# The dt tile ahead of the first SSD tile, and the softplus of dt in two pieces

**Profiler page.** One profiled execution on the slowest core, in us unless ns is written; L12 is line 12 of the kernel. 1 busy time (PEld: TensorE's weight loads), 2 busy tenths in 40 slices (PEclk: granted clock), 3 DMA queues, 4 the chain that ended last, 5 costly groups with the idle time before them and its releaser, 6 DMA issues.

```text
span 860.8 us, 15224 instructions; the slowest of 8 cores (855.2 to 860.8 us)
## 1 busy us (share of the span) xinstructions
PE 838.4 (97%) x5981; PEld 785.8 (91%) x5981; DVE 675.8 (79%) x994; ACT 505.1 (59%) x768; POOL 213.4 (25%) x159
## 2 busy tenths in 40 slices
PE   7999999999999999999999999999999999999996
PEld 7999999999999999999899997899999998677764
DVE  5998889897879885468999998846555579998886
ACT  6744444433344343446685868885556568687765
POOL 0022423333332334300000000167666640100000
PEclk9999999999999999999899999999999999999999
DMA  8623524334322415534644346654222237999994
GB/s 223 194 88 81 142 67 125 93 87 103 107 90 70 138 36 159 174 99 147 191 129 150 120 123 196 192 176 122 74 85 89 75 100 213 330 332 329 333 321 168
DMA packets 39238, 130.63 MB, mean 152 GB/s; under 512 B 4224, under 2 KB 6016, under 8 KB 39040
## 3 DMA queue, kind: packets, MB, share of 16 engines
q1 hardware_dynamic: 39024, 129.39, 49.5%
q10 hardware_dynamic: 144, 0.27, 0.1%
HBM read 129.12 MB, written 0.52 MB: 151 GB/s over the span
## 4 chain that ended last, share of the span: by engine, by line
PE 76%; DMA 10%; DVE 8%; ACT 4%; issue 2%; SPq 0%; ACTq 0%; DVEq 0%
PE slot L682 41%; PE slot L776 14%; DMA raw<-w_all 10%; PE aux L776 6%; DVE wlo L1458 4%; PE slot L798 4%; ACT whi L1058 2%; PE slot L692 2%; PE aux L692 1%; PE aux L858 1%; PE aux L972 1%; DVE ca L1675 1%; PE aux L827 1%; PE aux L1019 0%; PE aux L992 0%
## 5 line engine op out<-in xcount | busy, mean ns | idle before, releaser
L1058 ACT ACTIVATE whi<-raw 128x1024 fp32r<-128x1024 f32 (+4 forms) x260 | 238.6, 936 | 129.0 <-PE slot L776 70.8
L2110 POOL TENSOR_TENSOR wlo<-raw,whi 128x1024 fp32r<-128x1024 f32 (+3 forms) x72 | 139.1, 1935 | 493.7 <-ACT whi L1058 493.7
L1458 DVE TENSOR_TENSOR wlo<-raw,whi 128x1024 fp32r<-128x1024 f32 (+1 forms) x188 | 209.2, 1142 | 23.7 <-ACT whi L1058 22.3
L682 PE MATMUL slot<-x_ring,whi 128*128 128x266 f32 (+3 forms) x1248 | 165.6, 289 | 0.0
L682 PEld LDWEIGHTS slot<-x_ring,whi 128*128 128x128 f32 (+1 forms) x1248 | 157.5, 187 | 2.3 <-issue 1.4
L682 PE MATMUL slot<-x_ring,wlo 128*128 128x266 f32 (+3 forms) x624 | 85.4, 286 | 0.0
L682 PEld LDWEIGHTS slot<-x_ring,wlo 128*128 128x128 f32 (+1 forms) x624 | 80.2, 187 | 0.2
L776 PE MATMUL slot<-x_ring,whi 128*128 128x266 f32 x408 | 76.8, 286 | 0.0
L1058 ACT ACTIVATE whi<-s 128x512 fp32r<-128x512 f32 (+1 forms) x51 | 39.4, 772 | 45.5 <-PE slot L682 19.8
L776 PEld LDWEIGHTS slot<-x_ring,whi 128*128 128x128 f32 x408 | 63.7, 189 | 0.0
L776 PE MATMUL slot<-x_ring,wlo 128*128 128x266 f32 x204 | 58.3, 286 | 0.0
(11 more groups left out here) (338 smaller groups left out, 1774.7 us busy)
## 6 DMA issues: line engine op xcount, KB each, us to landing
raw<-w_all SPq DMA_DIRECT2D x195, 512.0 KB, 5.9
raw<-w_core SPq DMA_DIRECT2D x16, 512.0 KB, 4.6
raw<-w_all SPq DMA_DIRECT2D x16, 384.0 KB, 3.4
raw<-w_all SPq DMA_DIRECT2D x16, 320.0 KB, 3.0
row<-rvec SPq DMA_DIRECT2D x1, 2088.0 KB, 11.2
h<-x_in SPq DMA_DIRECT2D x7, 266.0 KB, 9.1
raw<-w_all SPq DMA_DIRECT2D x6, 256.0 KB, 9.3
mat<-cmat SPq DMA_DIRECT2D x1, 576.0 KB, 7.0
```

Of the source, the lines that this page charges most:

```text
L682: mm = pe.matmul(s[0:m, BANK * bank:BANK * bank + c], w[b % RING][:, m * i:m * (i + 1)], x(i, u, u + c), start=(i == 0 and n == 0), stop=( ...
L1058: ins = act.activation(whi[b % RING][:, c], src, ACT.Copy)
L1458: ins = dve.tensor_tensor(wlo[b % RING][:, v], src[:, 0:v.stop - v.start], whi[b % RING][:, v].bitcast(F32), sub)
L2110: ins = pool.tensor_tensor(wlo[b % RING][:, v], src[:, v.start - c.start:], whi[b % RING][:, v].bitcast(F32), ALU.subtract)
```

**Starting point.**

| | before |
|---|---|
| median of 3 runs | 863.06 us (862.49 to 863.56) |
| the profiled execution | 863.04 us |
| its span, slowest core | 860.8 us |
| busy TensorE (PE) / VectorE (DVE) / ScalarE (ACT) / GpSimd (POOL) | 97% / 79% / 59% / 25% |
| mean granted TensorE clock of that core | 0.995 |
| chain that ended last | PE 76%, DMA 10%, DVE 8%, ACT 4% |

**Task.**

```python
proj = rmsnorm(h) @ w_in
z, xbc, dt_raw, hq, hf, hi, hg, gates = split(proj)
xbc = silu(depthwise_conv_centred(xbc, conv_w, conv_b))    # 5 taps
dt = softplus(dt_raw.reshape(b, L, 2, SSD_HEADS) + dt_bias)
A = -exp(a_log)
y_fwd = ssd_chunked(x, dt[:, :, 0], A[0], B, C)            # sums of dt*A, exp of them, products
y_bwd = flip(ssd_chunked(flip(x), flip(dt[:, :, 1]), A[1], flip(B), flip(C)))
```

**Patch.** The 32-column dt tile is computed ahead of the first SSD tile, `ssd (0, 0)`, and read by VectorE within `norm2`. Its transposes (`dt_turn`) follow the first SSD tile. VectorE clears the buffers in `norm2`, takes dt in (bias, absolute value, maximum with zero) inside the first convolution, and computes the rest of the softplus behind the second convolution, with one weight low ahead of its first polynomial step and one ahead of its fifth. ScalarE makes the weight highs of the first hq tile ahead of the first SiLU. The diff, with the parts that only move lines cut:

```diff
+    tile("dt", 0, 1, KT * 2 * HEADS)
+    step("norm2")
     tile("ssd", (0, 0), 1)
-    step("norm2")
-    tile("dt", 0, 1, KT * 2 * HEADS)
+    step("dt_turn")
     tile("ssd", (0, 1), 1)
     step("conv", 0)
     own("hq", 0)
     step("conv", 1)
-    step("dt_turn")
     step("turn_h")
     tile("ssd", (0, 2), 1)
     own("hq", 1)
...
                     elif kind == "dt":
-                        ring_tile(arg, x_hi, x_lo, FULL, m=2 * HEADS)
+                        ring_tile(arg, x_hi, x_lo, FULL, m=2 * HEADS, ready=lambda i: pe.wait_ge(xl_ok, KT + i + 1))
                     elif kind == "ssd":
                         if a == (0, 0):
-                            ring_tile(arg, x_hi, x_lo, FULL, ready=lambda i: pe.wait_ge(xl_ok, KT + i + 1))
+                            ring_tile(arg, x_hi, x_lo, FULL)
...
-                    elif arg == 15:
-                        high_until(TILES[TILE["ga", 0]][3])
+                    elif arg in (0, 15):
+                        high_until(TILES[TILE["ga" if arg else "hq", 0]][3])
                     conv_out(arg)
...
+            def steps_in():
+
+                u = USE["dt_turn", 0]
+                dx, e = m["dtw"][0][:, :, :], m["dtw"][1][:, :, :]
+                own.wait()
+                a = aux_in(u)
...
+                dve.scalar_tensor_tensor(e, dx, -1.0, dx, mul, ALU.max).then_inc(dt_abs, 1)
+                dve.wait_ge(dt_abs, 1)
+                own.add(dve.tensor_scalar(dx, dx, 0.0, None, ALU.max))
...
                     elif i == 2:
                         low_until(ahead + k + 1)
+                    elif i == 0 and k == 1:
+                        steps_in()
+                        low_until(ahead)
                     elif k == 1:
...
                 elif name == "norm2":
                     dve.wait_ge(const_got, 32)
+                    own.add(dve.memset(m["dtw"][0][:, :, :], 0.0))
+                    own.add(dve.memset(ssd["bt"][:, 3, :], 0.0))
+                    for n in (1, 5):
+                        own.add(dve.memset(ssd["xw"][n][:, :], 0.0))
                     dve.wait_ge(rs_ok, 2)
+                    t, k = TILE["dt", 0], 2 * HEADS
+                    tile_in(t)
+                    dve.tensor_tensor(by_two(m["dtraw"][:, :]), two(slot[t % 2])[0:k], by_two(rs[0:k, :]), mul).then_inc(slot_free[t % 2], 1)
...
-                    ssd_in(0)
...
-                    elif kind == "ssd" and a != (0, 0):
+                    elif kind == "ssd":
                         ssd_in(4 * a[0] + a[1])
...
                 elif name == "dt_turn":
 
+                    low_until(next_tile(arg, name)[2] + RING + 1)
+                elif name == "conv" and arg == 0:
+
                     dx, e, q1, q2, poly = (v[:, :, :] for v in m["dtw"])
...
+                    nxt = next_tile(arg, name)[3]
                     dve.wait_ge(dt_exp, 2)
...
-                    nxt = next_tile(arg, name)[2]
                     for k in range(13, 1, -2):
 
-                        if k in (11, 3):
-                            low_until(nxt + (3 if k == 11 else RING + 1))
+                        if k in (13, 5):
+                            low_until(nxt + (1 if k == 13 else 2))
                         own.one(dve.scalar_tensor_tensor(poly, poly, 1.0 / k, q2, add, mul))
```

More of the change, by code:

```diff
@@ L1644, in gate_heads @@
                 dve.tensor_tensor(o, o, m["shg"][:, c], mul).then_inc(o_ok, 1)
+            def steps_in():
[3 more added lines that the diff above has]
+                a = aux_in(u)
+                bias = row[:, RDTB:RDTB + 2 * HEADS]
+                own.add(dve.tensor_tensor(dx[:, 0:4], a[:, 0:P].rearrange("p (c h) -> p c h", c=4), bias.unsqueeze(1).broadcast_to([P, 4, 2 * HEADS]), add))
+                dve.tensor_tensor(dx[0:XT, 4], a[0:XT, P:P + 2 * HEADS], bias[0:XT, :], add).then_inc(aux_free[u % 4], 1)
+                own.wait()
+                dve.wait_ge(*aux_read(u))
+                dve.scalar_tensor_tensor(e, dx, -1.0, dx, mul, ALU.max).then_inc(dt_abs, 1)
+                dve.wait_ge(dt_abs, 1)
+                own.add(dve.tensor_scalar(dx, dx, 0.0, None, ALU.max))
             def ssd_in(i):
```

**Effect.** The kernel needs nearly the same time, 0.21% more.

| | before | after |
|---|---|---|
| median (range, 16 runs each) | 862.75 us (861.94 to 864.11) | 864.77 us (863.75 to 866.54) |
| ratio to before, 95% interval | | 1.0021 (1.0014 to 1.0028) |
| the profiled execution | 863.04 us | 863.92 us |
| its span, slowest core (both times core 2) | 860.8 us | 861.7 us |
| mean span of the eight cores | 857.6 us | 859.5 us |

The kernel became slower by 2.0 us. The slowest cores of the two profiles differ by 0.9 us only: from the SSD stage's next group to the end the single cores take 428.6 to 433.7 us before and 429.4 to 431.3 us after, and the longest of these, 433.7, is core 2 before. The next group is the one that begins with the tile `ssd (1, 0)`.

What follows compares the result with a forecast made beforehand. TensorE was taken as the bound, stopped only by VectorE's late lows: 1.15 + 2.1 + 1.7 - 0.34 - 0.92 is 3.7 us later, the slow clock costing about the same. Forecast 866.0 us, range 861.8 to 869.2.

Steps and rivals of the forecast that it cites:

- What bounds the stage: Around the change TensorE runs almost without a gap; only VectorE's weight lows between convolutions and softplus can stop it.
- The first convolution starts later: First convolution, behind a tile of 6 us: starts some 4.4 us later and takes in 1.1 us of softplus.
- The wait for the weight high behind the exponential: At the first convolution: about 1.3 us for a weight high that ScalarE makes only after the exponential.
- The second convolution: On VectorE: starts at 397.8 and ends at 402.3, 5.6 us less a low of 1.2.
- The three waits: TensorE loses 1.15 us at the third ssd tile's low, 2.1 and 1.7 at the second hq tile's second and fourth.
- The sum: Softplus stretch: 1.15 + 2.1 + 1.7 - 0.34 - 0.92 is 3.7 us later.
- the 0.34 and 0.92 us of the old kernel: Waits before the change: second hq tile 0.34 us for its third low, dt sums 0.92 us for the softplus.
- The dt wait: At the dt sums: moving memsets and softplus intake forward can remove the 0.92 us wait for the softplus.
- The likeliest case of the prediction: Behind the late lows: a slow clock would cost about what it costs now, 3.4 us of full-speed work.
- A clock that falls already in the stalls: Granted clock falling already during TensorE's waits for lows: would cost 2 us more.
- A clock that does not fall: Granted clock staying up behind the late lows: would give 3.4 us back.
- The strongest other side: Lows in time, dt sums wait for nothing, clock stays up: takes away 0.92 and 3.4 us, 858.8 us; faster 0.14.

**Why the prediction was right, and which step missed.**

The main cause of the 2.0 us is where VectorE makes the weight lows that TensorE needs around the softplus. The change leaves the low of the third SSD tile inside the softplus, two of the four lows of the second hq tile behind it, and the last one inside the third convolution. TensorE waits 0.61, 1.75 and 1.35 us for them, and reaches the dt sums 3.03 us later behind the norm sums (36.06 against 33.03 us, on every core). With those lows put back in time and nothing else undone the dt sums start at 33.01 us, and the mean span of the eight cores is that of the kernel before (0.15 us above it in one session, 0.07 us below it in another, 0.5 to 0.7 us either way). With the lows made late in the old order of tiles the dt sums start at 36.07 us, and that kernel's time is 1.0038 (1.0013 to 1.0063) times the old one. The second cause is the clock of TensorE behind the dt sums, which gave back 1.4 us of the 3.03.

The changed execution was 0.96 us late at the norm sums (382.15 against 381.19 us). Where its events are compared with times of the old trace, 0.96 us is taken off: that is called the old count below.

- **What bounds the stage.** The prediction took TensorE as the bound and VectorE's queue as what can stop it. Right: from 395 to 418 us TensorE's only waits are those three.
- **The first convolution starts later.** Foretold 4.4 us; it starts 7.24 us behind the norm sums (389.39 less 382.15) and not 2.57 (383.76 less 381.19), so 4.7. The wait for the weight high behind the exponential was foretold at 1.3 us and is 1.20. The second convolution was foretold to end at 402.3 us; it ends at 403.15, on the old count 402.2.
- **The three waits: right in place, too large in size.** Foretold 1.15, 2.1 and 1.7 us; measured 0.61, 1.75 and 1.35. TensorE came for the two late lows of the hq tile when the prediction said it would (on the old count 410.5 and 415.3 us, foretold 410.5 and 415.4), but got them at 412.3 and 416.7 and not at 412.6 and 417.2: the work of VectorE ahead of them was put too long. The low of the third SSD tile ended at 405.9 and not 406.1, and TensorE came for it at 405.3 and not 404.95. Most of that is a later start of the tile, by 0.23 us, behind a first tile that is now a full SSD tile of 6.09 us and no longer the dt tile of 5.85 us.
- **The sum.** Foretold were the three waits less the 0.34 and 0.92 us of the old kernel, 3.7 us. The measured waits give 0.61 + 1.75 + 1.35 - 0.34 - 0.92 = 2.45 us by that sum, and the dt sums moved by 3.03. The sum leaves out two things: each wait sets the starts around it 0.20 to 0.28 us farther apart than its own length (the block with the wait of 1.75 us takes 3.41 us from its start to the next block's, one without a wait 1.39), and the 0.23 us above. So the waits were put 1.24 us too large, and 0.58 us that was missing hid part of it; that the sum came so near was in part luck.
- **The waits are one loss, not three.** The sum holds as the lag of the last low. With the second low of the hq tile alone made in time the wait of 1.75 us vanished and nothing was won: the lows behind it waited 1.52 and 1.60 us, and the dt sums started at 36.06 as before. With the last low alone made ahead of the third convolution they started at 34.4 us.
- **The dt wait.** The change does remove the 0.92 us wait of the dt sums, as foretold. TensorE now arrives later, and the softplus is done 3.4 us sooner (at 411.72, on the old count 410.76, against 414.17).
- **The clock: the step that missed.** The likeliest case of the prediction was that a slow clock behind the dt sums costs what it costs now. From the dt sums to the next group the quickest cores take 9.65 us; what the cores take on top was 2.8 us on average before, and 1.4 us after: 3.2 on three cores, 1.6 on one, nothing on four. That is why the stage lost 1.63 us on average and not 3.03, in line with 2.0 us in the time and not 3.7. A clock that falls already in the stalls was priced at 2 us more. On two of the four quick cores it did fall there, and it cost nothing, since the slow matmuls ran in time that TensorE would have spent waiting for the last low. A clock that does not fall was named too, with 3.4 us to give back; it held on the other two. That this is more than the chance of one execution is borne out by another kernel: the one with the second low alone moved, whose dt sums are just as late, had a mean granted clock of 0.9965 over 9 executions, against 0.9951 over 14 of the kernel before in the same session. What makes the clock fare so stays open: with the lows late in the old order of tiles it gave nothing back (0.9938 over 7).
- **To the end.** 1.63 us is 0.19%, within the measured 0.14 to 0.28%; the mean span grew by 1.95 us, 0.48 of it already there at the norm sums, which is the difference of two executions.
- **The forecast.** The sum alone gives 863.06 + 3.7 = 866.8 us, and the forecast of 866.0 lies 0.8 us below it without a term of its own. The time came out at 864.8, with the lag 0.7 us smaller than the sum and the clock giving back 1.4. The ratio of 1.0021 (1.0014 to 1.0028) lies on the border of 0.2% that the prediction drew between slower and the same, so the direction was right, and that the time came out beyond the 0.2% owes something to luck.
- **The strongest other side,** lows in time and a clock that stays up at 858.8 us, fails in its first half: the lows were late on every core.

The granted clock of the stretches at 418 us averages 0.68 on one core and 1.00 on another. The Trainium skill, "TensorE: Matmul & The Clock Gate", section "What's actually happening", tells of two states of the clock gate, 1.2 and 2.4 GHz; by it 0.68 is a stretch spent partly at either. The trace agrees: four matmuls of 512 columns take 1.09 or 1.10 us on core 3 and 2.01 us at 424.05 on core 2, with 1.05 us for the next two and then 0.63.

**What to carry to other kernels.**

Where one engine feeds another from a queue that also holds a long chain, count the feeds that stand ahead of each point at which the consumer comes for one: moving a chain earlier helps its reader by what it waited (0.92 us here) and costs whoever waits for the feeds it pushes back (here the reader's start moved by 3.03 us). Of several late feeds the last one sets the end; mend that one first (here it won back 1.6 us, and the second alone nothing). And count a stage on all cores from a common point: here the slowest cores of two profiles showed 0.9 us, the eight cores 1.95 us and the stage itself 3.03 us up to the dt sums.

**What the runs showed of the hardware that was not expected.**

The slow clock is not a fixed price of a stall. In one execution of the changed kernel, where all eight cores reach the dt sums at 36.04 to 36.07 us, the time from there to the next group was 9.7 us on four cores, 11.3 on one and 12.8 on three. On two of the four quick cores (1 and 7) the window from 412 to 418 us shows a clock of 0.72 and the third wait is missing, as core 1 shows:

```profile
412.50 1.05 PE L798 MATMUL slot<-wlo,x_ring 128*128 128x512 f32 x2 [1.75 <-DVE wlo L1458]
413.35 1.91 PE L798 MATMUL slot<-whi,x_ring 128*128 128x512 f32 x4
...
417.50 0.33 PE L935 MATMUL aux<-before,ones 128*128 128x64 f32 x2
```

There the clock fell while TensorE would have waited for the last low anyway, and cost nothing. On the other two (3 and 6) the waits are the same as on core 2, with the same short matmuls of the dt sums behind them, and yet the clock did not fall between 412 and 430 us. Before, with less waiting in the same stretch, it fell on every core at a place where TensorE had work. The cost was 1.6 to 1.7 us or 3.2 to 3.3 us, and twice 2.1 us.

The traces of the experiments add a contrast. With all lows in time and a single wait of 1.1 us right ahead of the dt sums, every core of both profiles took 11.35 us or more from there to the next group. With the last low alone put in time, so with waits of 0.6 and 1.75 us further ahead and none at the dt sums, 14 of 16 cores took 9.7 us; on five of the 16 the clock had fallen inside the tile before, for 1.5 us. What decides between the cases was not tried, and stays open.
